# A gated three-branch decoder layer on eight cores: squares moved to ScalarE, a second input block between the first attention blocks, LayerNorm overlapped, mask tables in 64 by 64 tiles

**Profile.** The page is one execution under the profiler, slowest core; times in us unless marked ns, Lnnn a source line. Parts: engine busy times, 40 slices in busy tenths (PEclk is TensorE's granted clock), DMA queues, the critical chain, the costliest instruction groups (busy, mean ns, idle before and its releaser), DMA issues.

```text
span 731.2 us, 10889 instructions; the slowest of 8 cores (716.3 to 731.2 us)
## 1 busy us (share of the span) xinstructions
PE 657.2 (90%) x3536; PEld 289.3 (40%) x3536; DVE 336.9 (46%) x515; ACT 288.3 (39%) x473; POOL 116.8 (16%) x145
## 2 busy tenths in 40 slices
PE   1557888999989999988899899999999999999985
PEld 0232333344434444433344344444444444444432
DVE  3981557554523455454443333334444444444435
ACT  2107344557423546545777722212222222222214
POOL 3491035000000000000200031122211222222210
PEclk9978899999999999999799999999999999999999
DMA  7958050091092422320799094021003000311112
GB/s 180 160 190 115 1 152 22 0 141 35 8 187 71 96 55 68 92 60 0 121 161 174 7 115 60 0 87 59 29 30 144 30 29 30 144 59 57 58 57 116
DMA packets 25830, 58.53 MB, mean 80 GB/s; under 512 B 3376, under 2 KB 15920, under 8 KB 23856
## 3 DMA queue, kind: packets, MB, share of 16 engines
q0 software_dynamic: 9344, 27.79, 21.6%
q1 hardware_dynamic: 16144, 29.83, 14.0%
q10 hardware_dynamic: 288, 0.22, 0.1%
HBM read 62.09 MB, written 8.39 MB: 96 GB/s over the span
## 4 chain that ended last, share of the span: by engine, by line
PE 71%; DVE 11%; ACT 8%; issue 5%; DMA 2%; SPq 1%; DVEq 0%; ACTq 0%
PE psum L313 39%; PE psum L551 11%; PE psum L569 7%; ACT arena L701 6%; DVE arena L939 5%; PE psum L490 4%; DVE arena L947 3%; PE psum L405 2%; DVE arena L943 2%; ACT L701 2%; SPq L1409 1%; DMA arena<-pos 1%; PE psum L410 1%; PE psum L521 1%; PE psum L332 1%
## 5 line engine op out<-in xcount | busy, mean ns | idle before, releaser
L313 PE MATMUL psum<-arena 128*128 128x512 bf16 x1664 | 386.6, 382 | 3.2 <-ACT arena L701 2.9
L313 PEld LDWEIGHTS psum<-arena 128*128 128x128 bf16 x1664 | 161.2, 98 | 208.8 <-issue 22.7
L701 ACT ACTIVATE arena<-psum 128x512 bf16<-128x512 f32 (+1 forms) x260 | 146.2, 594 | 231.5 <-PE psum L313 175.5
L939 DVE TENSOR_TENSOR arena<-psum,arena 128x512 f32<-128x512 f32 (+2 forms) x143 | 106.5, 746 | 158.7 <-PE psum L551 60.3
L701 ACT ACTIVATE arena<-arena 128x512 f32<-128x512 f32 (+5 forms) x111 | 76.6, 696 | 117.2 <-DVE arena L939 110.0
L1289 POOL TENSOR_TENSOR arena<-arena 128x512 f32<-128x512 f32 (+4 forms) x80 | 89.1, 1127 | 193.9 <-DVE arena L947 133.6
L939 DVE TENSOR_TENSOR arena<-arena 128x512 f32<-128x512 f32 (+2 forms) x104 | 65.3, 628 | 111.0 <-ACT arena L701 101.5
L551 PE MATMUL psum<-arena 128*128 128x512 bf16 x384 | 98.5, 379 | 0.0
L701 ACT ACTIVATE arena<-psum,arena 128x512 bf16<-128x512 f32 (+4 forms) x58 | 34.9, 649 | 67.7 <-PE psum L490 26.8
L569 PE MATMUL psum<-arena 128*128 128x512 bf16 x256 | 59.1, 387 | 2.6 <-DVE arena L939 2.6
L947 DVE SCALAR_TENSOR_TENSOR arena<-psum,arena 128x512 f32<-128x512 f32 (+2 forms) x52 | 37.0, 712 | 52.8 <-PE psum L551 44.2
(11 more groups left out here) (67 smaller groups left out, 221.1 us busy)
## 6 DMA issues: line engine op xcount, KB each, us to landing
arena<-win POOLq DMA_DIRECT2D x11, 1024.0 KB, 16.8
arena<-xtok SPq DMA_DIRECT2D x16, 512.0 KB, 5.1
arena<-xm SPq DMA_DIRECT2D x15, 512.0 KB, 7.1
arena<-arena SPq DMA_DIRECT2D x96, 67.5 KB, 2.1
out<-arena POOLq DMA_DIRECT2D x12, 512.0 KB, 3.0
arena<-wo POOLq DMA_DIRECT2D x3, 1024.0 KB, 29.3
arena<-arena SPq DMA_DIRECT2D x32, 67.4 KB, 2.0
arena<-win POOLq DMA_DIRECT2D x8, 256.0 KB, 12.0
```

What stands on the lines that cost most here:

```text
L313: ins = e.matmul(bank(b), lhsT=w[:, c, kc, :], rhs=src[:, kc, :], start=kc == 0, stop=kc == KC - 1)
L701: return e.activation(out=out, in_=in_, func=func, **kw)
L939: return e.tensor_tensor(out=out, in0=in0, in1=in1, op=op)
```

**Starting point.**

| | before |
|---|---|
| median of 3 runs (range) | 734.24 us (732.39 to 734.62) |
| the profiled execution | 732.87 us |
| its span, on the slowest core (all 8: 716.3 to 731.2) | 731.2 us |
| PE busy | 657.2 us (90%) |
| DVE busy | 336.9 us (46%) |
| ACT busy | 288.3 us (39%) |
| POOL busy | 116.8 us (16%) |
| ACT table loads | 27 of 1283 ns |

**Reference program.**

```python
h = rmsnorm(x, norm_g)                       # x (4, 4096, 1024)
q, k, v, g_attn, u_conv, g_conv, q_cross, g_cross, merge = split(h @ w_in)
a = sliding_window_attention(q, k, v, pos, sinks)  # window 128, 8 heads of 64, 2 kv heads, ALiBi
y_attn = (a * silu(g_attn)) @ w_o_attn
c = silu(layernorm(causal_depthwise_conv31(glu(u_conv))))
y_conv = (c * silu(g_conv)) @ w_pw + b_pw
m = cross_attention(q_cross, rmsnorm(mem) @ w_mem_kv)   # 256 memory tokens, 4 heads of 128
y_cross = (m * silu(g_cross)) @ w_o_cross
g = sigmoid(merge)                           # three gates of width 1024
x = x + (g[0]*y_attn + g[1]*y_conv + g[2]*y_cross) @ w_out
return rmsnorm(x, final_norm_g)
```

**Modification.** Squares of x and of the memory move from GpSimd to ScalarE, whole load pieces at a time. The k, q and statistics matmuls of x block 1 are put between attention blocks 0 to 3, and VectorE's list is reordered with them. GpSimd builds the convolution weights `Lw` later, in eight parts. Each mask table is added as four 64 by 64 tiles; for that the second half of a table is stored with its partition halves exchanged, in more and smaller instructions. GLU runs five chunks ahead of the convolution instead of four, LayerNorm's last multiply is delayed by a chunk, ScalarE's table loads are asked for by tiny activations ahead of their use, matmuls without a use stand at the start (`warm`), and the last two row tiles are scaled and stored in halves. The consts and positions come in one load.

```diff
+    def SQ_AT(bi, kc):
+        return (0 if bi == 0 else 1 + 4 * bi) + piece_of[bi][kc] + 1
 
...
+            def warm(n):
+
+                for _ in range(n):
+                    e.matmul(bank(7, 0, 128), lhsT=ones_bf, rhs=ones_bf, start=True, stop=True)
...
+                    e.wait_ge(S("sqA"), SQ_AT(bi, kc))
                     s = e.matmul(bank(sb), lhsT=ones_bf, rhs=sqx[bi][:, kc, :], start=kc == 0, stop=kc == KC - 1)
+                    if bi == 0 and kc in (1, 3, 5):
+                        warm(5)
...
-                        e.matmul(bank(b), lhsT=ident, rhs=table[:, g, :], start=True, stop=False)
+                        banks.open(e, ("s", B, kcb, g), 2 * kcb + g, "exp", 4 * B + 2 * kcb + g + 1)
+
+                    for g in range(2):
+                        for r in (0, 64):
+                            o = (r + 64 * g) % 128
+                            e.matmul(bank(2 * kcb + g)[o:o + 64, :], lhsT=ident[r:r + 64, r:r + 64],
+                                     rhs=table[r:r + 64, g, :], start=True, stop=False, tile_position=(r, o))
...
-                    e.wait_ge(S("Lw"), 1)
+                    e.wait_ge(S("Lw"), 8)
...
+
+                steps = [(nh, kc) for nh in range(2) for kc in range(KC)]
+                if t == 12:
+                    steps = [(nh, kc) for nh in range(2) for kc in range(KC - 1)] + [(0, KC - 1), (1, KC - 1)]
+                for nh, kc in steps:
+                    if ti == 0:
+                        e.wait_ge(S("merged"), 8 * tg + kc + 1)
+                    ins = e.matmul(bank(zb + nh), lhsT=merged[tg][:, kc, ti * 128:(ti + 1) * 128], rhs=wout[nh][:, kc, :],
+                                   start=kc == 0, stop=kc == KC - 1)
+                    if kc == KC - 1:
+                        ins.then_inc(S("bank%d" % (zb + nh)), 1)
...
             e.wait_ge(S("ones"), 1)
+            e.wait_ge(S("consts"), 16)
+            warm(48)
             raw_k_and_stats(0, 6, 0)
-            for c, b in ((0, 7), (1, 1), (2, 2)):
-                raw_q(0, c, b)
+            raw_q(0, 0, 7)
+            raw_q(0, 1, 1)
+            halo_stats(0)
+            raw_q(0, 2, 2)
             raw_q(0, 3, 3)
-            halo_stats(0)
             v_unit(0, 4)
             halo_unit(5)
             scores(0)
@@ -585,14 +606,16 @@
                 ga_unit(0, c)
             attend(0)
             scores(2)
+
+            raw_k_and_stats(1, 7, 6)
             attend(1)
             scores(3)
+            raw_q(1, 0, 6)
+            raw_q(1, 1, 7)
             attend(2)
+            raw_q(1, 2, 6)
+            raw_q(1, 3, 7)
             attend(3)
-
-            raw_k_and_stats(1, 0, 1)
-            for c, b in ((0, 2), (1, 3), (2, 6), (3, 7)):
-                raw_q(1, c, b)
             scores(4)
             v_unit(1, 6)
 
@@ -650,14 +673,16 @@
...
+                    elif n > 16:
+                        qc_unit(0, n - 17, side4())
                 ln_stats(tg)
                 if nx == NTG:
                     cross_scores(0)
...
+            def table(func):
+
+                tables[0] += 1
+                act(spare[:, tables[0]:tables[0] + 1], epsT[:, 0:1], func)
+
+            def piece_squares(bi, p):
+                k0, k1 = pieces[bi][p]
+                e.wait_ge(S("x%d_%d" % (bi, p)), 16)
+                act(sqx[bi][:, k0:k1, :], xs[bi % 2][:, k0:k1, :], AF.Square).then_inc(S("sqA"), 1)
...
                 for c in range(4):
+                    if c == 0:
+                        table(AF.Silu)
                     if c == 0 and tg >= 2:
                         e.wait_ge(S("gA"), 4 * tg - 4)
                     gate(("ga", tg, c), sgT[tg % 2][:, c, :], "sga")
+                table(AF.Ln)
...
+            for p in range(len(pieces[0])):
+                piece_squares(0, p)
             e.wait_ge(S("consts"), 16)
             act(esink, consts[:, C_SINK:C_SINK + 4], AF.Exp).then_inc(S("esink"), 1)
-            e.wait_ge(S("eps"), 1)
             rstd_of(("ss", 0), rstd[0][:, 0:TG], TG, 0)
             e.wait_ge(S("xh"), 16)
             act(sqh, xh, AF.Square).then_inc(S("sqh"), 1)
             rstd_of("ssh", rstd[0][:, TG:TG + HALO], HALO, 1)
             exps(0)
             exps(1)
+            piece_squares(1, 0)
             ga_gates(0)
+            piece_squares(1, 1)
+            piece_squares(1, 2)
+            piece_squares(1, 3)
             inverse(0)
             exps(2)
+            rstd_of(("ss", 1), rstd[1], TG, 2)
             inverse(1)
             exps(3)
+            piece_squares(2, 0)
+            piece_squares(2, 1)
             inverse(2)
-            rstd_of(("ss", 1), rstd[1], TG, 2)
+            piece_squares(2, 2)
+            piece_squares(2, 3)
             inverse(3)
...
+                if B in (5, 6):
+                    piece_squares(3, B - 5)
+                if B == 7:
+                    piece_squares(3, 2)
+                    piece_squares(3, 3)
...
-                        tanh(nx, c)
+                    n = 4 * tg + c + 5
+                    if n < 16:
+                        tanh(n // 4, n % 4)
+                table(AF.Ln)
                 ln_factor(tg)
                 if nx == NTG:
                     cross_exps(0)
+                table(AF.Silu)
...
+                    table(AF.Silu)
                     for c in range(4):
                         gx_gate(tg, c)
+                    table(AF.Ln)
...
+                for j in range(4):
+                    cols = slice(j * 128, (j + 1) * 128)
+                    ts(dst[:, 0, cols], dm, -8.0 * SLOPES[j], ALU.mult)
+                    ts(dst[0:64, 1, cols], dm[64:128, :], -8.0 * SLOPES[4 + j], ALU.mult)
+                    ins = ts(dst[64:128, 1, cols], dm[0:64, :], -8.0 * SLOPES[4 + j], ALU.mult)
...
+
+            def ln_gated(tg, c):
+                n = 4 * tg + c
                 e.wait_ge(S("swish"), n + 1)
                 e.wait_ge(S("sgc"), n + 1)
                 tt(gC[tg][:, c, :], stmp[c % 2], sgc[tg % 2][:, c, :], ALU.mult).then_inc(S("gC"), 1)
@@ -1145,7 +1219,6 @@
...
-            for B in range(3):
-                sums(B)
-                attended(B)
             for p in range(len(pieces[1])):
                 raw(1, p)
+            sums(0)
+            attended(0)
+            k_scaled(1)
+            sums(1)
+            attended(1)
+            normed(1, (0, 1))
+            q_scaled(1, 0)
+            q_scaled(1, 1)
+            sums(2)
+            normed(1, (2,))
+            attended(2)
+            normed(1, (3,))
+            q_scaled(1, 2)
+            normed(1, (4, 5))
+            q_scaled(1, 3)
             sums(3)
-            k_scaled(1)
-            q_scaled(1, 0)
+            normed(1, (6, 7))
...
-                        qc_out(0, c)
+                    n = 4 * tg + c + 5
+                    if n < 16:
+                        glu(n // 4, n % 4)
+                    elif n > 16:
+                        qc_out(0, n - 17)
                 ln_var(tg)
-                for c in range(4):
+                ln_chunk(tg, 0)
+                for c in range(1, 4):
                     ln_chunk(tg, c)
+                    ln_gated(tg, c - 1)
+                ln_gated(tg, 3)
...
+                e.wait_ge(S("rsfA"), 3)
+                stt(zbuf[14][:, cols], zbuf[14][:, cols], rsf[:, 14:15], fg[:, cols], ALU.mult, ALU.mult).then_inc(S("row14"), 1)
+
             e.wait_ge(S("xtok3"), 16 * 4)
-            for nh in range(2):
-                half = zbuf[15][:, nh * TG:(nh + 1) * TG]
-                e.wait_ge(*banks.full(("z", 15, nh)))
-                tt(half, bank(z_banks(15) + nh), half, ALU.add).then_inc(S("z"), 1)
-                e.wait_ge(S("z"), 16 + nh)
-                tt(zg[:, nh * TG:(nh + 1) * TG], half, fg[:, nh * TG:(nh + 1) * TG], ALU.mult).then_inc(S("zg"), 1)
-                if nh == 0:
-                    e.wait_ge(S("ssq"), 16)
-                    ts(half_sq, ssq[:, 15:16], 1.0 / D_MODEL, ALU.mult, RMS_EPS, ALU.add).then_inc(S("half_sq"), 1)
-            z_scale(14)
+            e.wait_ge(*banks.full(("z", 15, 0)))
+            tt(last_half(0), bank(z_banks(15)), last_half(0), ALU.add).then_inc(S("z"), 1)
+            scale14(0)
+            e.wait_ge(*banks.full(("z", 15, 1)))
...
-            def block_squares(bi):
-                if bi == 1:
-                    e.wait_ge(*banks.full(("ss", 0)))
-                if bi == 2:
-                    e.wait_ge(*banks.full("ssh"))
-                for kc in range(KC):
-                    e.wait_ge(S("x%d_%d" % (bi, piece_of[bi][kc])), 16)
-                    tt(sqx[bi][:, kc, :], xs[bi % 2][:, kc, :], xs[bi % 2][:, kc, :], ALU.mult).then_inc(S("sqP"), 1)
...
-            tt(Lw, E32.unsqueeze(1).to_broadcast([128, 128, 32]),
-               consts[:, C_WR:C_WR + 128].unsqueeze(2).to_broadcast([128, 128, 32]), ALU.mult).then_inc(S("Lw"), 1)
-
-            block_squares(1)
...
+            e.wait_ge(S("E32"), 3)
+            e.wait_ge(S("consts"), 16)
```

(118 more changed lines are left out.)

38 lines of the change are left out of this document (7 added, 31 removed).

**Effect.** New time over old: 0.9341, so faster.

685.36 us against 734.43 us (medians of 4 runs each, the two kernels on one chip): ratio 0.9341, 95% interval 0.9319 to 0.9362, so 49 us less where 26 were forecast. In some executions the cores of a die run at a lower granted clock and take longer; all times given here are of the others. In the profiled executions the slowest core has a span of 685.2 us, before 731.2. The cores also came together: 680.8 to 685.2 us, before 716.3 to 731.2.

A forecast was written before the change was run, and what follows sets the result against it. The prediction took TensorE to bound the kernel from 80 us on, with holes where the change acts. Its terms, 5 + 7 + 5 + 6 + 3 = 26 us, gave 708 us, 8 times in 10 between 695 and 722.

The forecast's parts named there:

- GpSimd beside VectorE at the start: Start: fifteen small VectorE scalings, 11.96 us beside GpSimd's weight multiply, should take 3 to 4 without it; counted 5 us.
- The 2 us: Start: part of some 7 us saved on VectorE's scalings, given back to more table pieces and saturated loads, leaving 5.
- x block 1 between the first attention blocks: First attention blocks, 70 to 80 and 90 to 100 us: filling TensorE's idle 3.4 and 3.6 us, regaining clock; 7 us.
- ScalarE has room in attention: Attention: squares move onto ScalarE, which was said to have room there; no size of its own in the sum.
- Masks in quadrants: Attention blocks: four quadrant tiles need at most 0.54 us instead of 0.97, in 16 blocks 7 us, of which 5 counted.
- LayerNorm and table loads: 340 to 380 us, TensorE idle 6.1 us: five chunks of lead and table loads taken ahead should win 6 us.
- Tail: Last 16.2 us, TensorE busy 8.2: halves and the wait by single chunk should save 3 us.
- The way to the other side: Start: late block 1 load stalls attention, ScalarE's squares precede exponentials; about 740 us, chance 0.03 for slower.

**Why the prediction was right in direction and half the size.**

The measured 49 us came mainly from two places where engines stopped holding each other up: GpSimd beside VectorE at the start, 14.0 us with that edit alone, and the round trip between VectorE and ScalarE in LayerNorm, 9.9 us lost when one multiply was put back. The forecast of 26 us had 5 and 6 for them. A third piece, the new place of x block 1, is worth 12.8 us in the changed kernel, but much of that only pays for the squares' move to ScalarE, which the forecast took as free.

- **GpSimd beside VectorE at the start: forecast 5 us, measured 14.0.** The forecast found the 7.13 us multiply on GpSimd that held fifteen small scalings of VectorE for 12 us, priced it at 7 and took off 2. Moving that multiply alone, in the old kernel, brought 735 to 721 us. The step that failed was to price the one collision that the first 30 us show and not what the delay led into: on five of eight cores, the slowest among them, VectorE came to the normalisation of the halo (the 128 tokens ahead of a core's own) just as GpSimd began its squares, and ten instructions took 9.95 us instead of 3.50. Nearly 8 us and 6.4 us together are the 14, and the time is that of the slowest core. The 2 us stood for more table pieces and for saturated loads. The pieces cost nothing: with the old tables VectorE was done with its scalings 4 us earlier and attention began no earlier. A load does hold the new start: the halo's tokens land late, and TensorE waits 0.8 to 3.2 us for their squares.

- **x block 1 between the first attention blocks: forecast 7 us, the stretch shrank by 5.9.** The forecast wanted to fill TensorE's idle time there and win back some clock. The size came out nearly, but in part by luck: 1.2 of the 5.9 came with the late multiply alone (43.3 to 42.1 us), and the term left out a cost. "ScalarE has room in attention" was wrong at this place: the squares in front of the softmax's reciprocal, with block 1 left behind attention block 3, made the stretch 8 us longer (50.2 against 42.1 us, the weight multiply being late in both). Taking the new order out of the changed kernel cost 12.8 us. Order and squares are one change: the order fills the hole that the squares make, and the squares' leaving GpSimd then wins 4.3 us in later attention.

- **Masks in quadrants: forecast 5 us, measured 1 to 3.** The rate was read rightly: 0.97 to 0.56 us a block. The step that failed was the multiplication by nearly all 16 blocks: with full masks back in the changed kernel the time rose from 685.4 to 687.8 us, not clearly beyond the runs' scatter. Up to the fifth block nothing was lost, and over the other eleven steps 2.8 us of a possible 4.5.

- **LayerNorm and table loads: forecast 6 us, measured 9.9 from the order of one multiply.** Here the mechanism failed, not only the size. The forecast gave the gain to the lead of five GLU chunks and to the table loads taken ahead, and did not name LayerNorm's last multiply, which VectorE now runs a chunk later. With lead and loads kept and that multiply alone put back, the swish (the activation behind LayerNorm) came every 3.0 us again and the kernel took 696.6 us; the stretch from the convolution of the last 512 columns to the first output rows took 177.0 us, where it had been 178.7 before the change and 167.3 after. So lead and loads brought at most 1.7 of the 11.4 us there, and without the loads ahead the kernel took 687.2 us, 1 to 2 more and within the scatter. The window was also too narrow: the forecast took the 6.1 us of idle TensorE from 340 to 380 us, but the waits of that chain begin at 321 us and come to 9.3, and the matmuls behind them run at the lower clock, another 5.7.

- **Tail: forecast 3 us, measured 3.3** from the first output rows to the end, but not in the tail itself. The wait by single chunk took away a wait of 2.57 us and slower matmuls before the last four row tiles (15.66 to 13.98 us). The halves show no gain: from the last matmul to the end it takes 8.8 us, before 7.9. That the size came out is luck.

- **The way to the other side,** attention stalled by a late block 1, did not come: on the slowest core VectorE waited 0.48 and 1.31 us for its pieces, done at 42 us, and the first softmax sum came at 51.9.

The large pieces were taken out of or put into different kernels, so they need not add up. The 14.0, 9.9 and 12.8 us, less the 2 that the squares' move cost by itself, come with masks, table loads and tail to 40 to 42 of 49 us. The rest was not tried alone: the earlier consts and positions (VectorE starts at 3.7 us, before at 8.4), the fifth GLU chunk that covers a 3.1 us wait of the first convolution for its copies, and the unused matmuls at the start. Of these last the trace shows that the first real matmuls behind them, from 12 to 18 us, ran at half the clock all the same.

**What to carry to other kernels.**

When a small instruction of VectorE takes many times its usual time, look at what GpSimd runs in the same microseconds, and move the large GpSimd instruction out of the stretch first: that one edit brought 14.0 of the 49 us here. Price a delay by what it makes the engine run into, on the slowest core, not only by the delay. And work moved to an engine with a low mean load still stands in front of something: give it a place where the others have work queued, or change the order with it. When several edits touch one stage, put each back alone before one of them is given the gain.

**What the runs showed of the hardware that was not expected.**

The scalings were not slowed evenly. One of them waited; minimum, median and longest of line 943 between 15 and 30 us on the slowest core before, in ns:

```profile
L943 DVE TENSOR_SCALAR arena<-arena x17: 206/278/8673, 16.2 to 29.9; 128x128 bf16<-128x128 f32 x9, 128x512 bf16<-128x512 f32 x6, 128x128 f32<-128x128 f32 x2
```

One instruction of 128x512 took 8.67 us, others of its shape 0.47. It began at 17.69 us, while GpSimd was still issuing loads, and ended at 26.36, just behind the end of GpSimd's 7.13 us multiply at 26.07. So it was held for the whole multiply and not slowed in proportion. Not every VectorE instruction is concerned: the multiplies with one of two inputs in PSUM took 0.68 us at 39.17 and 49.64 us, beside GpSimd's squares, as they do without them. The normalisations with both inputs in SBUF took two to three times as long (9.95 against 3.50 us for the ten, 10.78 against 5.39 for the eight of x block 2). The small ones of the halo went in step with the squares: 1.12 us instead of 0.34 for seven of the eight, beside squares of 1.08.

The Trainium skill, page "SBUF — State Buffer", section "Who interferes with whom", says that VectorE and GpSimd share one pair of SBUF ports as an exclusive lock, held for a whole instruction, and that a VectorE instruction with at most one SBUF input outside the two-port modes is not concerned. This case's trace agrees on the second point, with the 0.68 us above. The scaling that took 8.67 us has one SBUF input, so by that rule it was held only if it ran in a two-port mode; that fits the rule, but no row here names the mode.

Who pays is settled within a microsecond, and so by the landing of a load. Where GpSimd's first square began before or during the two larger instructions (128x512) of the ten, up to 1.1 us after their start, the ten took 9.8 us or more. Where it began 1.4 to 2.1 us after their start, among the eight small ones (128x128), the ten took 3.50 us, and it was the first square that waited: it took 2.3 to 3.1 us, the next ones 1.03. All eight cores fall this way; why the boundary lies there is not shown.
